# Weight units converted by halves, and the units at a stage's edges walked row tile by row tile

**Trace summary.** The page is one execution under the profiler, slowest core; times in us unless marked ns, Lnnn a source line. Parts: engine busy times, 40 slices in busy tenths (PEclk is TensorE's granted clock), DMA queues, the critical chain, the costliest instruction groups (busy, mean ns, idle before and its releaser), DMA issues.

```text
span 2113.7 us, 33128 instructions
## 1 busy us (share of the span) xinstructions
PE 1926.3 (91%) x13890; PEld 1500.4 (71%) x13890; DVE 1342.8 (64%) x1412; ACT 917.3 (43%) x1367; POOL 112.5 (5%) x139
## 2 busy tenths in 40 slices
PE   4888999999899998899999898998999888798999
PEld 3666887655687764687777677777777777776877
DVE  6776775563587734588755578875537645366465
ACT  3555444332544334544355554435435321335443
POOL 1001000110100000100000100001000302000000
PEclk9998999999999999999999999998989999999999
DMA  8763886564599931599933367983123000234552
GB/s 321 287 224 116 277 284 238 202 209 144 186 338 313 334 104 60 169 338 316 343 112 122 116 201 257 320 307 131 58 86 120 2 4 4 83 111 150 172 185 102
DMA packets 215401, 393.37 MB, mean 186 GB/s; under 512 B 11337, under 2 KB 130133, under 8 KB 199893
## 3 DMA queue, kind: packets, MB, share of 16 engines
q1 hardware_dynamic: 214741, 391.12, 54.0%
q0 software_dynamic: 512, 0.13, 0.0%
HBM read 390.17 MB, written 1.05 MB: 185 GB/s over the span
## 4 chain that ended last, share of the span: by engine, by line
PE 57%; DVE 24%; ACT 10%; issue 6%; DMA 2%; POOL 0%; DVEq 0%; ACTq 0%; SPq 0%; POOLq 0%
PE G L2161 12%; PE G L2163 11%; PE G L2162 11%; DVE w_lo L1443 11%; PE G L2367 6%; DVE acc L1496 5%; ACT w_hi L939 5%; PE G L2462 2%; PE A L2756 2%; ACT full L1004 1%; PE G L2770 1%; DMA raw<-in_ffn_w_down 1%; DVE act_st L1781 1%; PE A L2768 1%; DVE n_st L1553 1%
## 5 line engine op out<-in xcount | busy, mean ns | idle before, releaser
L1443 DVE TENSOR_TENSOR w_lo<-raw,w_hi 128x2048 fp32r<-128x2048 f32 (+2 forms) x237 | 513.4, 2166 | 285.4 <-ACT w_hi L939 274.8
L939 ACT CAST w_hi<-raw 128x2048 fp32r<-128x2048 f32 (+1 forms) x230 | 427.7, 1860 | 532.7 <-PE G L2163 479.8
L2161 PE MATMUL G<-w_hi,h_hi 128*128 128x512 f32 (+2 forms) x1232 | 491.3, 399 | 29.6 <-DVE w_lo L1443 12.1
L2163 PE MATMUL G<-w_hi,h_lo 128*128 128x512 f32 (+2 forms) x1232 | 480.9, 390 | 0.0
L2162 PE MATMUL G<-w_lo,h_hi 128*128 128x512 f32 (+2 forms) x1232 | 480.6, 390 | 0.0
L1496 DVE SCALAR_TENSOR_TENSOR acc<-raw,c_col,acc 128x2048 f32<-128x2048 f32 x120 | 282.0, 2350 | 43.3 <-DMA raw<-in_ada_w 22.5
L2161 PEld LDWEIGHTS G<-w_hi,h_hi 128*128 128x128 f32 x1232 | 235.0, 191 | 85.1 <-issue 40.0
L2163 PEld LDWEIGHTS G<-w_hi,h_lo 128*128 128x128 f32 x1232 | 234.1, 190 | 49.3
L2162 PEld LDWEIGHTS G<-w_lo,h_hi 128*128 128x128 f32 x1232 | 235.4, 191 | 45.1
L2161 PE MATMUL G<-w_hi,act_hi 128*128 128x512 f32 (+2 forms) x624 | 243.8, 391 | 24.0 <-DVE w_lo L1443 21.6
L2163 PE MATMUL G<-w_hi,act_lo 128*128 128x512 f32 (+2 forms) x624 | 241.0, 386 | 0.0
(11 more groups left out here) (402 smaller groups left out, 2097.4 us busy)
## 6 DMA issues: line engine op xcount, KB each, us to landing
raw<-in_ada_w SPq DMA_DIRECT2D x96, 1024.0 KB, 5.1
raw<-in_ffn_w_gate SPq DMA_DIRECT2D x88, 512.0 KB, 4.0
raw<-in_ffn_w_up SPq DMA_DIRECT2D x88, 512.0 KB, 5.1
raw<-in_ffn_w_down SPq DMA_DIRECT2D x40, 1024.0 KB, 5.2
raw<-in_w_mlp SPq DMA_DIRECT2D x32, 1024.0 KB, 5.3
raw<-in_w_ada SPq DMA_DIRECT2D x24, 1024.0 KB, 5.4
raw<-in_w_in SPq DMA_DIRECT2D x18, 1024.0 KB, 5.3
raw<-in_sb_w_in SPq DMA_DIRECT2D x32, 512.0 KB, 4.8
```

Of the source, the lines that this page charges most:

```text
L939: nc.scalar.copy(w_hi[:, c % 2, 0:len(kts), 0:n], raw[:, slot].rearrange("p (k n) -> p k n", k=UNIT_K)[:, 0:len(kts), 0:n])\
L1443: return nc.vector.tensor_tensor(w_lo[:, c % 2, ks, 0:n], raw[:, slot].rearrange("p (k n) -> p k n", k=UNIT_K)[:, ks, 0:n], w_hi[:, c % 2, ...
L2161: nc.tensor.matmul(banks[t][:, 0:n], x_hi[:, kt, ts], w_hi[:, u % 2, i, 0:n], start=st, stop=False)
L2163: ins = nc.tensor.matmul(banks[t][:, 0:n], x_lo[:, kt, ts], w_hi[:, u % 2, i, 0:n], start=False, stop=en)
```

**Old kernel.**

- median of 3: 2118.93 us (2117.68 to 2123.82)
- span of the profiled execution: 2113.7 us
- TensorE (PE) busy: 1926.3 us, 91%
- VectorE (DVE) busy: 1342.8 us, 64%
- ScalarE (ACT) busy: 917.3 us, 43%
- DMA: 393.37 MB, mean 186 GB/s
- granted TensorE clock, mean: 0.972
- chain of waits, by engine: PE 57%, DVE 24%, ACT 10%, issue 6%, DMA 2%

**Computes.**

```python
def rms_norm(x, gain):
    xf = x.astype(jnp.float32)
    var = jnp.mean(xf * xf, axis=-1, keepdims=True)
    return (xf * lax.rsqrt(var + EPS)).astype(x.dtype) * gain

def modulate(h, shift, scale):
    return h * (1.0 + scale) + shift

def swiglu(h, w_gate, w_up, w_down):
    return (jax.nn.silu(h @ w_gate) * (h @ w_up)) @ w_down
...
    for i in range(DEPTH):
        mod = c_act @ ada_w[i] + ada_b[i]
        sh1, sc1, g1, sh2, sc2, g2 = [m[:, None, :] for m in jnp.split(mod, 6, axis=-1)]
        h = modulate(rms_norm(x, norm_gain[i, 0]), sh1, sc1)
...
        x = x + g1 * y
        h = modulate(rms_norm(x, norm_gain[i, 1]), sh2, sc2)
        x = x + g2 * swiglu(h, ffn_w_gate[i], ffn_w_up[i], ffn_w_down[i])
    return x
```

**Modification.** A unit is converted in two halves of two 128-row blocks, each with its own count on the semaphores; the converted buffers are four halves deep in the same memory. The products of a half come in the order: all with the high activation, then those with the low one. A stage's first two units, and the last two of a feed-forward part, are a `pair`: row tile 0 goes through both units, then row tile 1. (A mixer's last unit was and is alone in this.) The column sums that make the next modulation stand behind tile 0's last products; the transposes of tile 0's norm (`norm_turn(0)`) stand inside tile 1's products of the old stage, those of tile 1 inside tile 0's products of the new one; in a native mixer the former stand behind all products. Norm, transposes and splits now go tile by tile on all engines. ScalarE's logarithm reads the sum of squares itself. A ring slot is freed by the count of the conversion or of the sum, with no separate signal of VectorE.

```diff
 UNIT_K = 4
+HALF_K = 2
+HALVES = UNIT_K // HALF_K
...
         w_hi_t, w_hi_off = at("w_hi", 2 * 2048, F32R)
-        w_hi = w_hi_t[:, :].rearrange("p (s k n) -> p s k n", s=2, k=UNIT_K)
+        w_hi = w_hi_t[:, :].rearrange("p (s k n) -> p s k n", s=2 * HALVES, k=HALF_K)
...
+        first_half, half_done_at, done_at = {}, [], [0]
+        for u, x in enumerate(units):
+            if x[0] == "native":
+                done_at.append(done_at[-1] + 1)
+                continue
+            first_half[u] = len(half_done_at)
+            half_done_at += [done_at[-1] + j + 1 for j in halves_of(u)]
+            done_at.append(half_done_at[-1])
         unit_of = dict(zip([i for i, load in enumerate(loads) if load[0] != "ada"], range(len(units))))
...
+                elif s >= RING and loads[s - RING][0] == "unit":
+                    sp.wait_ge(lo_ready, low_parts(unit_of[s - RING]))
                 elif s >= RING:
-                    sp.wait_ge(raw_free, freed_by_dve(s - RING + 1))
+                    sp.wait_ge(acc_done, nth_ada[s - RING] + 1)
+                    if loads[s - RING][1] == LAT and loads[s - RING][2] < KT:
+                        sp.wait_ge(accc_done, loads[s - RING][2] + 1)
...
+            def convert_half(j):
+                if j == 0:
+                    k.u += 1
+                u = k.u - 1
                 if units[u][0] == "native":
                     return
...
+                if j == 0:
+                    k.half = k.next_load(loads, "unit")
+                slot, count, (_, _, kts, n) = k.half
+                hc = first_half[u] + j
                 act.wait_ge(landed[slot], count)
...
+                if hc >= 2 * HALVES:
+                    act.wait_ge(gemm_done, half_done_at[hc - 2 * HALVES])
+                nc.scalar.copy(w_hi[:, hc % (2 * HALVES), :, 0:n], landed_half(slot, j)[:, :, 0:n]).then_inc(hi_ready, 1)
+            def convert():
+                if k.u == len(units):
+                    return
+                for j in halves_of(k.u):
+                    convert_half(j)
...
+            def norm(l, which, gain, dst=h_hi, x=x_res, x_end=None, piece=None, native=False, early=False, evac=lambda: None):
                 m = k.m
                 k.m += 1
...
+                def root(t):
+                    act.wait_ge(sum_ready, m + 1)
+                    act.wait_ge(ss_ready, 3 * m + 2 + t)
+                    nc.scalar.activation(rms_y[:, t:t + 1], ssq[:, t, 1:2], ACT.Ln, scale=1.0 / D, bias=ssum[:, t:t + 1]).then_inc(exp_ready, 1)
+                    n_exp[0] += 1
+                    act.wait_ge(exp_ready, n_exp[0])
+                    nc.scalar.activation(rms_y[:, t:t + 1], rms_y[:, t:t + 1], ACT.Exp, scale=-0.5).then_inc(root_ready, 1)
+                if x_end is not None:
+                    k.tails += 1
+                    act.wait_ge(x_half, k.tails)
+                square_of(0, 1, x).then_inc(ss_ready, 1)
+                root(0)
+                if x_end is None:
+                    square_of(1, 1, x).then_inc(ss_ready, 1)
+                    root(1)
                 if piece is not None:
                     modulation(l, piece)
+                if native:
+                    k.u += 2
+                elif not early:
+                    convert()
                 act.wait_ge(gsc_ready, m + 1)
...
+                def turned(t, half):
+                    act.wait_ge(norm_T, 4 * m + 2 * t + half + 1)
+                    def emit(out):
                         for c in range(KT // 2):
...
+                            at = KT // 2 * half + c
+                            ins = nc.scalar.activation(out[:, c], A[t + 2 * half][:, c * P:c * P + P], ACT.Identity, scale=gsc[:, l % 2, gain + at:gain + at + 1],
+                                                       bias=mod[:, l % 2, which + at:which + at + 1])
                         return ins
...
+                    kts, ts = slice(KT // 2 * half, KT // 2 * half + KT // 2), slice(t * P, t * P + P)
+                    if native:
+                        k.f += 1
+                        emit(h32[:, kts, ts]).then_inc(split_full, 1)
+                    else:
+                        split(dst[:, kts, ts], lambda full_st: emit(full_st.rearrange("p (a n) -> p a n", n=P)))
+                turned(0, 0)
+                if not native:
+                    convert_half(0)
+                turned(0, 1)
+                if x_end is not None:
+                    act.wait_ge(x_ready, x_end)
+                    square_of(1, 1, x).then_inc(ss_ready, 1)
+                    root(1)
+                evac()
+                if not native:
+                    convert_half(1)
+                turned(1, 0)
+                turned(1, 1)
             n_exp = [0]
...
+                if j == 0:
                     k.half = k.next_load(loads, "unit")
                 slot, _, (_, _, kts, n) = k.half
...
+                hc = first_half[u] + j
+                w_hi_half, w_lo_half = (x[:, hc % (2 * HALVES), :, 0:n] for x in (w_hi, w_lo))
+                dve.wait_ge(hi_ready, hc + 1)
+                if hc >= 2 * HALVES:
+                    dve.wait_ge(gemm_done, half_done_at[hc - 2 * HALVES])
+                nc.vector.tensor_tensor(w_lo_half, landed_half(slot, j)[:, :, 0:n], w_hi_half.bitcast(F32), ALU.subtract).then_inc(lo_ready, 1)
+            def convert():
+                if k.u == len(units):
+                    return
+                for j in halves_of(k.u):
+                    convert_half(j)
...
@@ -1504,9 +1518,6 @@
                             dve.wait_ge(accc_done, n)
                         nc.vector.scalar_tensor_tensor(out=acc_c, in0=raw[:, slot], scalar=c_col[:, 2 * KT + n:2 * KT + n + 1], in1=acc_c,
                                                        op0=ALU.mult, op1=ALU.add).then_inc(accc_done, 1)
-                        dve.wait_ge(accc_done, n + 1)
-                    dve.wait_ge(acc_done, k.a)
-                    dve.sem_inc(raw_free, 1)
...
+            def norm(x=x_res, lo=h_lo, hi=h_hi, gain=lambda: None, last=None, native=False, early=False):
                 m = k.m
                 k.m += 1
...
+                def scale_rows(t):
+                    v, y, z = rms_v[:, t:t + 1], rms_y[:, t:t + 1], rms_t[:, t:t + 1]
                     dve.wait_ge(ss_ready, 3 * m + 2 + t)
...
+                    link(nc.vector.scalar_tensor_tensor(out=v, in0=ssq[:, t, 1:2], scalar=1.0 / D, in1=ssum[:, t:t + 1], op0=ALU.mult, op1=ALU.add))
+                    dve.wait_ge(root_ready, 2 * m + t + 1)
                     link(nc.vector.scalar_tensor_tensor(out=z, in0=y, scalar=y, in1=v, op0=ALU.mult, op1=ALU.mult))
                     link(nc.vector.scalar_tensor_tensor(out=z, in0=z, scalar=-3.0, in1=y, op0=ALU.add, op1=ALU.mult))
                     nc.vector.tensor_scalar(n_st[:, t], x[:, t], z, -0.5, ALU.mult, ALU.mult).then_inc(n_ready, 1)
+                def split_at(t, half):
+                    kts, ts = slice(KT // 2 * half, KT // 2 * half + KT // 2), slice(t * P, t * P + P)
+                    split(lo[:, kts, ts], hi[:, kts, ts])
                 if last is not None:
                     last_residual(0, *last)
+                if early:
                     convert_half(0)
...
+                dve.wait_ge(ss_ready, 3 * m + 1)
+                nc.vector.tensor_scalar(ssum, ssq[:, :, 0], 1.0 / D, EPS, ALU.mult, ALU.add).then_inc(sum_ready, 1)
+                dve.wait_ge(sum_ready, m + 1)
                 scale_rows(0)
...
+                if last is None:
+                    scale_rows(1)
                 gain()
                 if native:
...
+                    last_residual(1, *last)
+                    scale_rows(1)
+                    k.u += 2
                     return
...
+                if early:
+                    convert_half(1)
+                    last_residual(1, *last)
+                    split_at(0, 0)
+                else:
+                    convert()
+                    split_at(0, 0)
+                    if last is not None:
+                        last_residual(1, *last)
+                convert_half(0)
+                split_at(0, 1)
+                if last is not None:
+                    scale_rows(1)
+                convert_half(1)
+                split_at(1, 0)
+                split_at(1, 1)
...
+            def half_products(u, j, t, x_hi, x_lo, kts, bank, first, last, n=512, ready=None):
+                hc = first_half[u] + j
+                at = hc % (2 * HALVES)
+                ts = slice(t * P, t * P + P)
+                ks = kts[HALF_K * j:HALF_K * j + HALF_K]
+                if t == 0:
+                    pe.wait_ge(hi_ready, hc + 1)
+                    pe.wait_ge(lo_ready, hc + 1)
+                if ready is not None:
+                    pe.wait_ge(split_hi, ready - k.native)
+                for i, kt in enumerate(ks):
```

(119 more changed lines are left out.)

256 lines of the change are left out of this document (59 added, 197 removed).

**Predicted.** TensorE, busy 91% of the span, was taken to set the time. From 2119 us, 45 saved at the edges and 6 added for smaller instructions gave about 2080 us, range 2056 to 2108.

**Effect.** Run time went down by 3.8%.

The changed kernel takes 2037.36 us (median of 4, 2030.85 to 2047.38) against 2119.98 us for the kernel before: a ratio of 0.9617, 95% interval 0.9584 to 0.9651, some 83 us less. The forecast was 2080 us with a range down to 2056.

What follows compares the result with a forecast made beforehand.

Steps and rivals of the forecast that it cites:

- 45 for the edges: Between stages: sums and norms moved beside products save about 4.5 us at each of some ten edges, 45 us.
- 6 for the smaller instructions: Where modulation-weight sums fill VectorE, 5 to 8 us of the added conversion time reach the end.
- gives some of that back: Unit conversions: finer hand-over recovers part of the cost of smaller instructions; no size given.
- 35 were forecast: VectorE's conversions by halves: 0.15 us more for each unit, about 35 us over 237 conversions.
- the 0.15: VectorE's added time for each unit: a half costs 1.22 us where the whole takes 2.29.
- the one edge that was read: Layer 0, mixer to feed-forward: 19.3 us to the second unit, 7 to 8 of it wait and low clock.
- only trade one wait for another: Feed-forward parts: VectorE already full, extra instruction time and hand-overs reach TensorE, about 2135 us; slower by over 0.3%: chance 0.07.
- the three waits named: TensorE at stage edges: waits of 27.4 us for normed rows, 33.7 for low weight parts, 8.5 for low activations.

**Why the prediction was wrong.**

**The direction was right, the size was half.** The forecast was 2080 us, the sum 2119 - 45 for the edges + 6 for the smaller instructions; the kernel takes 2037 us, ratio 0.9617 (0.9584 to 0.9651).

**The main cause of the gain is the conversion by halves inside the stages.** Put alone into the kernel before, it gave 2061.8 us, a ratio of 0.9725 (0.9711 to 0.974), 58 of the 83 us. The second cause is the direct freeing of the ring slots, with which VectorE no longer waits for its own conversions and sums in order to signal: alone 2093.8 us, 0.9876 (0.9851 to 0.9901), and 21 us on top of the halves. Both together, with none of the new edges, gave 2040.3 us, 0.9636 (0.9604 to 0.9668), which can't be told from the whole change.

**The step that failed first: the change was said to act only at the edges, and the halves were priced as a cost, +6 us.** The prediction counted what a smaller instruction adds to VectorE and said that finer hand-over "gives some of that back". It had the evidence for more on the page: TensorE waited 33.7 us for low weight parts in 22 waits, and it noted that not all lay at the edges, but carried no term for the rest. In the trace 23 of the 33.7 us lie inside the four feed-forward parts. Two buffers of one unit each give the converters the time of one unit's products. ScalarE's 1.9 us and VectorE's 2.3, in a row, fit into the 5.4 us of a full unit, but not into the 2.7 of a unit of two blocks, nor with a sum of 2.35 us in front. So TensorE stood 1.75 us twice in each feed-forward part, and more in the layer with 32 sums. With the whole change that inside of layer 1 went from 171.3 to 163.1 us, TensorE never idle in it, and with the halves alone to 162.9; in a mixer that uses its weights unconverted it stayed 122.6 us. Part of this is that a unit of two blocks now takes one half and not a whole buffer, so that the unit behind it is begun sooner; how much, no run shows.

The work that the halves add was near what was forecast, and next to none of it reached the end. Put in alone, they took VectorE's conversions from 513.4 to 534.3 us, 21 more where 35 were forecast, and ScalarE's from 427.7 to 461.5, 34 more. Two halves in a row take VectorE 2.35 us against 2.29 for the whole, 0.06 more; only a half that stands alone costs the 1.22 us from which the 0.15 came. That VectorE's busy time over the whole change stayed (1342.8 and 1341.1 us) comes from the dropped waits, which, put in alone, took it to 1323.1.

**The second: the edges, -45 us.** For the one edge that was read, between mixer and feed-forward part of layer 0, 4.5 us were forecast; from the same product to the same product it took 43.2 us before and takes 38.7, 4.5 less. But the ten edges are not alike, they gained 0.0 to 4.7 us and 28.6 together, and even that doesn't reach the end. Between the kernel with halves and direct freeing and the changed one, in which only the edges and the order of the products differ, TensorE's wait for normed rows falls from 26.6 to 5.2 us and the ten edge stretches are 20 us shorter; the rest is 17 us longer, and the medians differ by 3 us. Of the 17, 6 arise at the start of layer 0: the first two units are a pair and hold both converted buffers, and the third waits 2.96 us for its low part. The two took 17.2 to 19.3 us in all six kernels with the new edges and 13.0 to 14.3 in all four with the old. Another 5 lie in the latent layer, 442.3 us at a granted 0.97 against 447.6 at 0.96; whether the new edges cause that or these two executions differ in it by chance, the runs don't settle.

The new edges also need the halves: with whole units they made the kernel 35 us slower (2129.1 against 2093.8 us), and TensorE waited 42 times for low parts, 55.1 us. A pair that goes tile by tile holds both converted buffers until its second tile, and the unit behind it is converted too late. The prediction had named this outcome, that the edges "only trade one wait for another", for 2135 us, with smaller instructions and full VectorE as its cause; 2129 us came with the whole instructions, and the cause was the buffers held. In the changed kernel, letting TensorE begin a unit only when both halves were converted gave 38 us of the gain back, two thirds of it at the edges, while freeing a half only when all products of its unit were done changed nothing that can be told (2043.95 us, 0.9631 to 0.9659).

**The third: a part of the change had no term at all.** The dropped waits of VectorE stood in the diff as a simplification. Each costs 0.22 to 0.33 us where VectorE has work waiting: from a sum to the next conversion 2.59 us with the wait, 2.26 without. In the kernel with halves this made VectorE set the pace in layer 3's feed-forward part, mostly 11.5 us for a panel against TensorE's 11.35, and in one panel with four sums TensorE waited 4.3 us for an activation and then ran some 5 us at the lower clock. That part took 11 us longer, layer 0's mixer 7. The slots also come free earlier, which the runs don't separate from the waits.

**What held.** TensorE's products set the time, and the three waits named, 69.6 us, are down to 16.6 us, with one for ScalarE's high part of the activation as a new one of 8.1. But the new edges, which ended nearly all of the wait for normed rows, were worth 3 to 4 us of time. At the example's edge the norm's chain is nearly hidden: from the last old product to the end of the second new unit TensorE is busy 12.57 of 14.00 us, at a granted clock of 1.00; before, the clock was 0.73 from there to the start of the second unit. The Trainium skill, page "Perfetto Trace Analysis", section "Identifying the Most-Contended Engine", warns that the busy share of matrix products is a poor measure of how close TensorE is to its limit, since they are pipelined. The traces agree: in the inside of layer 1 the profile shows 5.8 us of idle time where 8.2 were gained, as a product's end is drawn some 0.16 us behind the start of the next.

**What to carry to other kernels.**

With two buffers between a converter and TensorE, compare the whole latency from a buffer's release to the next unit's readiness, all engines of the chain in a row and with the longest thing that may stand before them in each queue, to the time of the shortest unit; where it doesn't fit, halve the grain before touching anything else. Ask of each large wait where it lies before giving it to one part of a change. Price every wait of a busy engine for its own result, also one that only frees a slot. A reordering that holds buffers longer should be tried only once the grain is fine enough, and its local saving is not its effect on the end.

**What the runs showed of the hardware that was not expected.**

A wait of VectorE for its own last instruction costs 0.22 to 0.33 us here: the conversion behind a sum of 2.35 us starts 2.26 us after it without such a wait, and 2.59 us with it; an instruction behind a half's conversion starts 1.14 us after it without, and 1.36 to 1.43 with it. The Trainium skill, "Perfetto Trace Analysis", section "DVE / Act Engine Instruction (TENSOR_ADD, Activation, etc)", says that the drawn end of an instruction is the acknowledged write, that the next may begin to read before, and that the semaphore's update is seen by the engines only later; the 0.09 us of overlap and the 0.24 us of gap agree with it. The Trainium skill's page "VectorE: DVE Perf Modes", section "The DRAIN you can't avoid", reports that eight copies with a semaphore after each took as long as with one at the end; an update alone may cost nothing, but with the wait behind it these runs show up to 0.33 us for each instruction, and the measurement decides.

Two VectorE instructions of 1024 columns in a row take 2.35 us, one of 2048 columns 2.29: splitting cost 0.06 us, although one of 1024 alone is drawn as 1.22.
